# Rebuilding the state-space stage of a hybrid decoder step: exponents from scaled triangles, sample states inside the chunk loop

## The chip, the cores and the metric

The kernel runs on one core of a Trainium2 chip. The core has TensorE (matrix products into PSUM, eight banks of 512 float32 a partition), VectorE, ScalarE and GpSimd (element-wise work), and SyncE, whose queue (SP) issues most transfers. The metric is the device time of one execution in microseconds; the median of three executions counts.

## What is computed

The reference is one inference step of a two-layer decoder trunk, for a prompt of 1024 rows and for 8 samples of 4 rows each, in float32. Layer 0 has a retention and a sparse-attention mixer, layer 1 a pooling and a Mamba-2 (state-space) mixer, and both a SwiGLU. The change lies in the state-space part of layer 1, and there the reference computes, for each chunk of 128 rows and each of 8 heads (64 channels, 128 states, two groups of four heads that share b and c):

```
cs  = cumsum(dt * A)                      # over the chunk's rows
lm  = exp(cs[i] - cs[j])  where j <= i, else 0
sc  = (c[i] . b[j]) * lm * dt[j]
y   = sc @ x + (c[i] . h) * exp(cs[i])
h   = h * exp(cs[-1]) + sum_j b[j] x[j] exp(cs[-1] - cs[j]) dt[j]
```

h runs on from chunk to chunk. Then `y = (y + d_skip * x) * silu(z)`, an RMS norm over each of the two groups of 256 channels, and a gain. For the samples the same is done on one chunk of 4 rows each, with a given old state each (512 x 128 numbers); the new states are outputs, and so is the prompt's last one. The pooling mixer's small product (`pool_w`) falls into the same stage.

## The kernel before, in words

The whole step is a chain of stages with a barrier between any two. `stage_odd` prepares layer 1's projections (`stage_odd_project`) and then calls `stage_ssd`, the only function that the change touches; the output projection follows behind a barrier. Everything in `stage_ssd` is written out by hand for each engine: the order of the instructions is the order in the code, and an engine waits at counters (semaphores) that others raise.

There are nine tiles (`TILES`): eight chunks of the prompt (`SMP` = 8) and one with the 32 sample rows (`rows(c)` gives 128 or 32). The stage runs in this order.

- **Head.** TensorE makes cumulative sums in five small products (L3006 to L3011), and once more by head as rows, which VectorE splits into a high and a low part (L3197, L3201). ScalarE takes exponentials of them (L3137 to L3140). `mix` (L3029, L3031) is the pooling product, four tiles, which ScalarE scales out of PSUM (L3145). Then each of the 8 samples' old states (loaded by L2944, two buffers) is turned by four TensorE transposes (L3044) and copied to `hs` by VectorE (L3210). Only then does `sums(0)` begin.
- **Chunk loop.** `sums(c + 1)` puts cs[i] of eight heads and the causal mask into PSUM by six products (L3060 with the mask, L3062 with the two diagonal tables `dgh`, `dgl`, 8 rows, that GpSimd's `diagonal` builds at L2977). ScalarE takes eight exponentials with the bias -cs[j] (L3155). `pairs` (L3070) makes c . b, and VectorE's `weight` (L3227) multiplies it in. TensorE multiplies c with the state (L3087), makes the state's update (L3091) and, with 64 columns a head, sc @ x (L3104). VectorE scales x by dt (L3217), updates the state (L3238, L3239), puts y together (L3247 to L3254), multiplies it by silu(z) (L3255) and sums its squares (L3258). GpSimd scales x for the update (L2986) and by the skip (L3000).
- **Samples.** In the ninth turn the old states are multiplied with c of the samples in 32 instructions (L3098). Behind the loop each sample goes through a chain of its own: VectorE masks x to one sample (L3264) and decays the state (L3266), TensorE makes the update (L3116), VectorE adds (L3268), TensorE turns the result (L3123), ScalarE copies it (L3165), SP stores it (L2950).
- **Norm.** VectorE and ScalarE make the root (L3270, L3167; ScalarE loads another function table for it), VectorE scales nine tiles (L3275), TensorE turns each (L3130), ScalarE copies each out in four pieces with the gain (L3171).

SP's queue issues the small loads, the eight state loads, then the reload of the residual `xt` (L2946, eight pieces of 528 KB), then the state stores.

## Time and profile before

| | us |
|---|---|
| median of three executions | 2999.56 (2996.31 to 3002.37) |
| the profiled execution, its own time | 2997.13 |
| its span, first to last instruction | 2995.4 |
| state-space stage in it | 1921.2 to 2098.7 |
| mean granted clock of TensorE | 0.964 |

Times inside the span count from its first instruction. Engines are PE (TensorE), PEld (its weight loads), DVE (VectorE), ACT (ScalarE), POOL (GpSimd). A float32 product is two PE instructions. The granted clock is given as a share of 2.4 GHz. In a timeline row, "x6" joins neighbours of one kind, and what stands in brackets is the idle time before it and what ended that. Ends of PE instructions are modelled, so that from the start of one to the start of the next is the safer measure where work follows at once.

### The profile page before, as it was taken

The numbers are of one execution on the slowest core, as the hardware profiler recorded it, in microseconds if no ns is written. First come the engines' busy times: TensorE is split into PE (matmuls) and PEld (weight loads), VectorE is DVE, ScalarE is ACT, GpSimd is POOL, SyncE is SP. The second block draws the span as 40 slices with busy tenths as digits, with TensorE's granted clock in tenths as the row PEclk, the third lists the DMA queues.
The fourth block names the chain that finished last, engine by engine and source line by source line (L and its number), as shares of the span: only waits on it lengthen the run. The fifth ranks groups of instructions, "written<-read, shape, count | busy, mean of one in ns | idle before, by whom it ended". The sixth has DMA issues, their size and how long they took to land. (4 is left out here: it accounts for less than half of the span.)

```text
span 2995.4 us, 39248 instructions
## 1 busy us (share of the span) xinstructions
PE 2842.6 (95%) x16521; PEld 2613.5 (87%) x16521; DVE 1511.2 (50%) x1989; ACT 713.4 (24%) x1335; POOL 357.5 (12%) x343
## 2 busy tenths in 40 slices
PE   6989999988889999999999999887899999999998
PEld 6967787766389999999999999754899999999998
DVE  4589887874035333333433675375353333334344
ACT  4433232543132111111111322222321111111110
POOL 2357134131300000000000000060000000000000
PEclk8999999999999999999999999966999999999999
DMA  5024354041341112111111211111211121111111
GB/s 179 16 84 123 110 145 140 21 150 33 109 129 36 43 43 62 45 42 42 42 42 57 84 42 47 35 67 32 71 36 43 43 63 43 43 43 43 43 57 59
DMA packets 226321, 193.55 MB, mean 65 GB/s; under 512 B 23067, under 2 KB 185135, under 8 KB 226025
## 3 DMA queue, kind: packets, MB, share of 16 engines
q1 hardware_dynamic: 218577, 168.94, 18.9%
q0 software_dynamic: 7584, 22.30, 2.3%
q8 instruction: 121, 1.98, 0.3%
q14 instruction: 39, 0.32, 0.0%
HBM read 155.33 MB, written 35.73 MB: 64 GB/s over the span
## 5 line engine op out<-in xcount | busy, mean ns | idle before, releaser
L2239 DVE TENSOR_TENSOR xt<-ps,xt 128x1056 f32<-128x1056 f32 x176 | 220.9, 1256 | 185.5 <-PE ps L1973 185.5
L2084 PE MATMUL ps<-ffn_high,f_whG 128*128 128x352 f32 x1056 | 228.6, 324 | 4.9 <-PEq L1801 3.5
L2084 PE MATMUL ps<-ffn_high,f_whU 128*128 128x352 f32 x1056 | 228.4, 324 | 0.0
L2084 PE MATMUL ps<-ffn_high,f_wlU 128*128 128x352 f32 x1056 | 227.6, 323 | 0.0
L2084 PE MATMUL ps<-ffn_high,f_wlG 128*128 128x352 f32 x1056 | 227.5, 323 | 0.0
L2084 PE MATMUL ps<-ffn_low,f_whU 128*128 128x352 f32 x1056 | 227.4, 323 | 0.0
L2084 PE MATMUL ps<-ffn_low,f_whG 128*128 128x352 f32 x1056 | 225.3, 323 | 0.0
L1121 PE MATMUL ps<-pe_wh,even_high 128*128 128x512 f32 (+1 forms) x504 | 204.8, 406 | 12.1 <-POOL pe_wl L822 12.1
L1973 PE MATMUL ps<-f_hidh,f_whD 128*128 128x352 f32 x960 | 207.8, 324 | 0.6 <-DVE xt L2239 0.6
L1973 PE MATMUL ps<-f_hidh,f_wlD 128*128 128x352 f32 x960 | 206.9, 323 | 0.0
L1973 PE MATMUL ps<-f_hidl,f_whD 128*128 128x352 f32 x960 | 206.7, 323 | 0.0
L1122 PE MATMUL ps<-pe_wl,even_high 128*128 128x512 f32 (+1 forms) x504 | 199.9, 397 | 0.0
L1123 PE MATMUL ps<-pe_wh,even_low 128*128 128x512 f32 (+1 forms) x504 | 199.1, 395 | 0.0
L2084 PEld LDWEIGHTS ps<-ffn_high,f_whG 128*128 128x128 f32 x1056 | 179.7, 189 | 6.0 <-issue 6.0
L2084 PEld LDWEIGHTS ps<-ffn_high,f_wlU 128*128 128x128 f32 x1056 | 181.3, 188 | 0.0
L2084 PEld LDWEIGHTS ps<-ffn_high,f_wlG 128*128 128x128 f32 x1056 | 181.2, 188 | 0.0
L2084 PEld LDWEIGHTS ps<-ffn_high,f_whU 128*128 128x128 f32 x1056 | 179.9, 189 | 0.0
L2084 PEld LDWEIGHTS ps<-ffn_low,f_whU 128*128 128x128 f32 x1056 | 179.3, 188 | 0.0
L2084 PEld LDWEIGHTS ps<-ffn_low,f_whG 128*128 128x128 f32 x1056 | 178.9, 188 | 0.0
L678 DVE MAX8 pe_best<-score 128x8 f32<-128x512 f32 (+5 forms) x192 | 171.0, 891 | 5.4
L686 DVE MATCH_REPLACE8 score<-pe_best,score 128x512 f32<-128x512 f32 (+5 forms) x192 | 168.2, 876 | 0.0
L1973 PEld LDWEIGHTS ps<-f_hidh,f_wlD 128*128 128x128 f32 x960 | 164.9, 188 | 0.0
(515 smaller groups left out, 5033.2 us busy)
## 6 DMA issues: line engine op xcount, KB each, us to landing
pe_raw<-in_w_in_even_dram SPq DMA_DIRECT2D x56, 256.0 KB, 3.3
ht_even<-in_w_gate_dram SPq DMA_DIRECT2D x22, 512.0 KB, 5.1
ht_even<-in_w_up_dram SPq DMA_DIRECT2D x22, 512.0 KB, 6.3
ht_even<-in_w_down_dram SPq DMA_DIRECT2D x22, 512.0 KB, 3.9
ht_odd<-in_w_gate_dram SPq DMA_DIRECT2D x22, 512.0 KB, 5.1
ht_odd<-in_w_up_dram SPq DMA_DIRECT2D x22, 512.0 KB, 5.9
ht_odd<-in_w_down_dram SPq DMA_DIRECT2D x22, 512.0 KB, 3.9
xt_spill<-xt SPq DMA_DIRECT2D x16, 528.0 KB, 6.2
```

Source lines behind the costliest of these rows:

```text
L678: dve.max(top, area).then_inc(found, 1)
L686: dve.match_replace(area, top, area, TAKEN).then_inc(replaced, 1)
L1121: pe.matmul(to, high, wh[:, s % WS, :], start=(k == 0), stop=False)
L1122: pe.matmul(to, high, wl[:, s % WS, :], start=False, stop=False)
L1123: last = pe.matmul(to, low, wh[:, s % WS, :], start=False, stop=(k == KD - 1))
L1973: last = pe.matmul(g.ps[0:out_rows, b0 + c, 0:THIRD], lhs, rhs[:, c * THIRD:(c + 1) * THIRD], start=(first and n == 0), stop=(final and n ...
L2084: last = pe.matmul(g.ps[:, (0 if kind == "G" else 3) + c, 0:THIRD], lhs[kind][:, k * P:(k + 1) * P], rhs[:, k, c * THIRD:(c + 1) * THIRD], ...
L2239: dve.tensor_tensor(xv, g.ps[:, 3 * (m % 2):3 * (m % 2) + 3, 0:THIRD], xv, ALU.add).then_inc(added, 1)
```

## The change

The exponents are made in another way. For each head ScalarE scales a table of ones on and above the diagonal (`upper`, 128 x 128) by a[j] (`ramps`, two halves of four heads); one float32 product with a table of ones then gives cs[i] for all rows, added to the mask's product in the same bank (`sums`). The head sums, their split, the diagonal tables and GpSimd's work on them go. `sums(0)` and the first exponentials stand ahead of the pooling product.

The samples move into the chunk loop, sample c with chunk c. TensorE turns the old state in (`turn_in`), VectorE decays it from PSUM into `hn`, ScalarE copies it to `hs`; TensorE makes the sample's update from rows that GpSimd has masked once for all samples (`bz`), VectorE adds it, and in the next turn TensorE turns the new state out (`turn_out`), ScalarE copies it, SP stores it. The sample product of the ninth turn stays.

Scaling x by dt moves from VectorE to GpSimd (`scale_steps`), which also adds the state's part to the skip's (`joined`). VectorE multiplies y by the gate; the squares move to ScalarE. `pairs(c + 1)` moves behind the 64-column products. The gain is loaded as 128 equal rows and goes into the norm's VectorE instruction (two of 256 columns a tile instead of one of 512), so that ScalarE copies each turned tile out in one piece. SP issues two state loads, the gain and `xt` first, and the other loads and the stores by turns.

The lines that go stand in the listing above; here are those that come, with what stays around them.

```diff
+ramp = turned_off[:, 2 * SH * P:3 * SH * P].rearrange("p (s h i) -> p s h i", s=2, h=SH // 2)
+hn = turned_off[:, 3 * SH * P:4 * SH * P].rearrange("p (s n) -> p s n", s=2)
...
 @block.sync
+    load(0)
+    load(1)
+    sp.dma_start(gains[:, :], g.ins["ssm_norm"][0].partition_broadcast(P)).then_inc(small_in, 16)
     for k in range(KD):
         sp.dma_start(g.xt[:, k, :], g.xt_spill[:, k, :]).then_inc(x_in, 16)
+    for c in range(NB):
+        if c >= 1:
+            store(c - 1)
+        if c + 2 < NB:
+            sp.wait_ge(st_turned, c + 1)
+            load(c + 2)
+    store(NB - 1)
+    store(NB)
...
 @block.gpsimd
+    scale_steps(0)
     pool.wait_ge(w_ready, 1)
+    scale_ends(0)
+    pool.tensor_tensor(heads(xws[:, :]), heads(g.xtm[0:NS, SMP, :]), spread(wend[0:NS, SMP, :], 1, SP),
+                       ALU.mult).then_inc(s_xw, 1)
+    skip(0)
+    pool.wait_ge(mixed, 4)
+    pool.tensor_tensor(bz, spread(g.btm[0:NS, SMP, :], 0, NB), spread(g.c("seq_of")[0:NS, :], 1, 2 * SN), ALU.mult
+                       ).then_inc(s_split, 1)
     for c in range(TILES):
         n = rows(c)
+        if c + 1 < SMP:
+            scale_ends(c + 1)
         if c + 1 < TILES:
+            scale_steps(c + 1)
+        if c >= 1:
+            pool.wait_ge(carried, c)
+            pool.wait_ge(skipped, c + 1)
+            pool.tensor_tensor(g.xtm[0:n, c, :], g.xtm[0:n, c, :], t1[0:n, :], ALU.add).then_inc(joined, 1)
+        if c + 1 < TILES:
+            skip(c + 1)
+        if c < 2:
+            pool.tensor_tensor(cz[:, c, :, :], spread(g.xb[:, CT + c, SEQ:T], 0, NB),
+                               g.c("col_seq").rearrange("p (b t) -> p b t", b=NB), ALU.mult).then_inc(s_laid, 1)
...
 @block.tensor
+    def sums(c):
+        n = rows(c)
+        for half in range(2):
+            pe.wait_ge(ramped, 2 * c + half + 1)
+            if c >= 1:
+                pe.wait_ge(decay, 2 * c + half - 1)
+            to = g.ps[0:n, half, 0:4 * n]
+            pe.matmul(to, causalr[:, :] if c < SMP else newr[:, :], spread(identr[0:n, 0:n], 0, 4),
+                      start=True, stop=False)
+            pe.matmul(to, g.c("ones")[0:n, 0:n], ramp[0:n, half, :, 0:n], start=False, stop=True
+                      ).then_inc(spread_done, 1)
...
+    def update_sample(b):
+        if b >= 1:
+            pe.wait_ge(o_copied, b)
+        else:
+            pe.wait_ge(s_split, 1)
+            pe.wait_ge(s_xw, 1)
+        for q in range(2):
+            last = pe.matmul(g.ps[:, 7, q * 256:(q + 1) * 256], bz[:, b, q * P:(q + 1) * P],
+                             xws[:, q * 256:(q + 1) * 256], start=True, stop=True)
+        last.then_inc(s_up, 1)
+    def turn_out(b):
+        pe.wait_ge(s_new, b + 1)
+        for m in range(4):
+            last = pe.transpose(g.ps[:, 7, m * P:(m + 1) * P], hn[:, b % 2, m * P:(m + 1) * P], ident)
+        last.then_inc(o_turned, 1)
+    pe.wait_ge(tables_ready, 1)
     sums(0)
+    for m in range(4):
+        mix(m)
+    pe.wait_ge(mix_placed, 3)
...
     for c in range(TILES):
         n = rows(c)
         if c + 1 < TILES:
             sums(c + 1)
         if c >= 1:
+            turn_out(c - 1)
         if c < SMP:
+            turn_in(c)
             if c >= 1:
+                pe.wait_ge(state, c)
+                if c >= 2:
+                    pe.wait_ge(carried, c - 1)
                 for q in range(2):
+                    last = pe.matmul(g.ps[:, 4, q * 256:(q + 1) * 256], g.xb[:, CT + q, cols],
+                                     h0[:, q * 256:(q + 1) * 256], start=True, stop=True)
+                last.then_inc(crossed, 1)
             pe.wait_ge(xs_w, c + 1)
             for q in range(2):
                 last = pe.matmul(g.ps[:, 5, q * 256:(q + 1) * 256], g.btm[:, c, q * P:(q + 1) * P],
                                  xw[:, c % 2, q * 256:(q + 1) * 256], start=True, stop=True)
             last.then_inc(updated, 1)
+            update_sample(c)
         else:
             pe.wait_ge(s_laid, 2)
+            pe.wait_ge(st_placed, NB)
+            pe.wait_ge(carried, c - 1)
             for q in range(2):
                 for b in range(NB):
+                    last = pe.matmul(g.ps[0:NS, 4, q * 256:(q + 1) * 256], cz[:, q, b, :],
+                                     hs[:, b, q * 256:(q + 1) * 256], start=(b == 0), stop=(b == NB - 1))
+            last.then_inc(crossed, 1)
+            pe.wait_ge(state, SMP)
+            for m in range(4):
+                last = pe.transpose(g.ps[:, 6, m * P:(m + 1) * P], h0[:, m * P:(m + 1) * P], ident)
+            last.then_inc(o_turned, 1)
         pe.wait_ge(weighted, c + 1)
+        pe.wait_ge(xs, c + 1)
+        if c >= 1:
+            pe.wait_ge(y_sum, c)
         for h in range(SH):
             last = pe.matmul(g.ps[0:n, 3, h * SP:(h + 1) * SP], ee[0:n, c % 2, h, 0:n],
                              xd[0:n, c % 2, h * SP:(h + 1) * SP], start=True, stop=True)
         last.then_inc(made, 1)
+        if c + 1 < TILES:
+            pairs(c + 1)
...
 @block.scalar
+    def ramps(c):
+        n = rows(c)
+        steps = g.c("upper") if c < SMP else g.c("upper_s")[0:NS, :]
+        for half in range(2):
+            if c >= 1:
+                act.wait_ge(spread_done, 2 * c + half - 1)
+            for h in range(4):
+                col = 4 * half + h
+                last = act.activation(ramp[0:n, half, h, 0:n], steps, ACT.Copy, scale=a[0:n, c, col:col + 1])
+            last.then_inc(ramped, 1)
+    def decays(c):
+        n = rows(c)
+        if c >= 2:
+            act.wait_ge(made, c - 1)
+        for half in range(2):
+            act.wait_ge(spread_done, 2 * c + half + 1)
+            for h in range(4):
+                col = 4 * half + h
+                last = act.activation(ee[0:n, c % 2, col, 0:n], g.ps[0:n, half, h * n:(h + 1) * n], ACT.Exp,
+                                      bias=ncs[0:n, c, col:col + 1])
+            last.then_inc(decay, 1)
+    def copy_out(n):
+        act.wait_ge(o_turned, n + 1)
+        if n >= 2:
+            act.wait_ge(o_stored[n % 2], 16 * (n // 2))
+        act.copy(nat_out[:, n % 2, :], g.ps[:, 7 if n < NB else 6, :]).then_inc(o_copied, 1)
+    def squares(c):
+        act.wait_ge(gated, c + 1)
+        for q in range(2):
+            part = slice(q * 256, (q + 1) * 256)
+            last = act.activation(g.z[:, c, part], g.xtm[:, c, part], ACT.Square,
+                                  accum_out=rs[:, 2 * c + q:2 * c + q + 1])
+        last.then_inc(squared, 1)
+    ramps(0)
     act.wait_ge(cum_ready, 1)
     act.activation(ex[:, :, :], cs[:, :, :], ACT.Exp)
     act.activation(wend[:, :, :], wend[:, :, :], ACT.Exp)
     act.activation(eend[:, :, :], eend[:, :, :], ACT.Exp)
     act.activation(eend_s[:, :, :], eend_s[:, :, :], ACT.Exp).then_inc(powers, 1)
+    act.wait_ge(negative, 1)
+    decays(0)
     act.wait_ge(mix_in, 32)
     for m in range(4):
         act.wait_ge(mixed, m + 1)
         b0 = (2, 5)[m % 2]
         act.activation(g.ht[:, m, :].rearrange("p (c n) -> p c n", c=3), g.ps[:, b0:b0 + 3, 0:THIRD], ACT.Copy,
                        scale=pool_scale[:, m:m + 1]).then_inc(mix_placed, 1)
+    ramps(1)
     for c in range(TILES):
+        if c >= 1:
+            copy_out(c - 1)
+        if c + 1 < TILES:
+            decays(c + 1)
+        if c < SMP:
+            act.wait_ge(st_scaled, c + 1)
+            act.copy(hs[:, c, :], g.ps[:, 6, :]).then_inc(st_placed, 1)
+        if c + 2 < TILES:
+            ramps(c + 2)
+        if c >= 1:
+            squares(c - 1)
+    copy_out(NB)
+    squares(TILES - 1)
     act.wait_ge(rms, 1)
     act.activation(rs[:, :], rs[:, :], ACT.Sqrt).then_inc(root, 1)
     for t in range(TILES):
         act.wait_ge(y_turned, t + 1)
+        act.copy(g.ht[:, 4:8, t * P:t * P + rows(t)],
+                 g.ps[:, 2 + t % 2, :].rearrange("p (k i) -> p k i", k=4)[:, :, 0:rows(t)]).then_inc(y_placed, 1)
...
 @block.vector
+    def weight(c):
         n = rows(c)
+        dve.wait_ge(decay, 2 * c + 2)
         dve.wait_ge(products, c + 1)
         ev = ee[0:n, c % 2, :, 0:n].rearrange("p (a h) i -> p a h i", a=2)
         bc = g.ps[0:n, 2, 0:256].rearrange("p (q i) -> p q i", q=2)[:, :, 0:n]
         dve.tensor_tensor(ev, ev, spread(bc, 1, 4), ALU.mult).then_inc(weighted, 1)
     weight(0)
     for c in range(TILES):
         n = rows(c)
+        if c >= 1:
+            dve.wait_ge(crossed, c)
+            if c >= 2:
+                dve.wait_ge(joined, c - 1)
+            dve.tensor_tensor(heads(t1[0:n, :]), heads(g.ps[0:n, 4, :]), spread(ex[0:n, c, :], 1, SP), ALU.mult
+                              ).then_inc(carried, 1)
         if c < SMP:
+            dve.wait_ge(st_turned, c + 1)
+            if c >= 2:
+                dve.wait_ge(o_turned, c - 1)
+            dve.tensor_tensor(heads(hn[:, c % 2, :]), heads(g.ps[:, 6, :]), spread(eend_s[:, c, :], 1, SP), ALU.mult
+                              ).then_inc(st_scaled, 1)
             dve.wait_ge(updated, c + 1)
             if c >= 1:
                 link(dve.tensor_tensor(heads(h0[:, :]), heads(h0[:, :]), spread(eend[:, c, :], 1, SP), ALU.mult))
                 dve.tensor_tensor(h0[:, :], g.ps[:, 5, :], h0[:, :], ALU.add).then_inc(state, 1)
             else:
                 dve.tensor_copy(h0[:, :], g.ps[:, 5, :]).then_inc(state, 1)
         dve.wait_ge(made, c + 1)
+        if c >= 1:
+            dve.wait_ge(joined, c)
+        else:
+            dve.wait_ge(skipped, 1)
+        dve.tensor_tensor(g.xtm[0:n, c, :], g.ps[0:n, 3, :], g.xtm[0:n, c, :], ALU.add).then_inc(y_sum, 1)
+        if c < SMP:
+            dve.wait_ge(s_up, c + 1)
+            dve.wait_ge(st_scaled, c + 1)
+            dve.tensor_tensor(hn[:, c % 2, :], g.ps[:, 7, :], hn[:, c % 2, :], ALU.add).then_inc(s_new, 1)
         if c + 1 < TILES:
             weight(c + 1)
+        dve.wait_ge(y_sum, c + 1)
+        dve.tensor_tensor(g.xtm[:, c, :], g.xtm[:, c, :], g.z[:, c, :], ALU.mult).then_inc(gated, 1)
+    dve.wait_ge(squared, TILES)
     dve.tensor_scalar(rs[:, :], rs[:, :], 1.0 / 256, EPS, ALU.mult, ALU.add).then_inc(rms, 1)
     dve.wait_ge(root, 1)
     link(dve.reciprocal(rs[:, :], rs[:, :]))
+    dve.wait_ge(small_in, 16)
     for c in range(TILES):
+        for q in range(2):
+            part = slice(q * 256, (q + 1) * 256)
+            last = dve.scalar_tensor_tensor(out=g.xtm[:, c, part], in0=g.xtm[:, c, part],
+                                            scalar=rs[:, 2 * c + q:2 * c + q + 1], in1=gains[:, part],
+                                            op0=ALU.mult, op1=ALU.mult)
+        last.then_inc(normed, 1)
```

## Rows read from the trace of the kernel before

**Rows 1.** The page, part 1: busy time and share of the span, by engine.
```profile
PE 2842.6 (95%) x16521; PEld 2613.5 (87%) x16521; DVE 1511.2 (50%) x1989; ACT 713.4 (24%) x1335; POOL 357.5 (12%) x343
```

**Rows 2.** Busy time by stretch: PE, PEld, DVE, ACT, POOL, then PEclk, DMA share, GB/s.
```profile
1961.40:1981.00 19.60, 19.54 (x57) 14.12 (x57) 10.63 (x12) 4.34 (x16) 13.48 (x11) 0.50 0.05 20
1961.40:2040.10 78.70, 67.45 (x268) 51.22 (x269) 64.83 (x89) 16.66 (x64) 47.64 (x32) 0.70 0.01 5
2040.10:2048.80 8.70, 8.67 (x52) 4.77 (x52) 2.61 (x7) 0.00 (x0) 0.00 (x0) 1.00 0.01 2
2048.80:2084.90 36.10, 24.89 (x64) 14.92 (x64) 16.57 (x33) 5.28 (x10) 0.00 (x0) 0.55 0.20 58
```

**Rows 3.** Timeline of TensorE, head of the stage: start us, us, engine, line, what.
```profile
1922.41 3.08 PE L3014 MATMUL ps<-cst,od_a 128*8 128x128 f32 x16
...
1929.42 3.78 PE L3029 MATMUL ps<-od_up,sd_pool_w 128*128 128x352 f32 x6 [3.72 <-DVE sd_t L3204]
...
1935.19 1.97 PE L3029 MATMUL ps<-od_up,sd_pool_w 128*128 128x352 f32 x6
...
1938.95 0.31 PE L3031 MATMUL ps<-od_us,sd_pool_w 128*128 128x32 f32 x2
...
1961.46 0.80 PE L3060 MATMUL ps<-sd_ident,sd_causal 128*128 128x512 f32 x1 [2.72 <-POOL sd_diag_low L2977]
```

**Rows 4.** Timeline of TensorE where the granted clock was 1.00.
```profile
1939.09 0.63 PE L3044 MATMUL ps<-cst,sd_nat 128*128 128x128 f32 x4
...
1998.35 0.61 PE L3070 MATMUL ps<-od_xb 128*128 128x128 f32 x4
1998.80 1.90 PE L3104 MATMUL ps<-sd_xd,od_xb 128*128 128x64 f32 x16
...
2000.50 0.47 PE L3060 MATMUL ps<-sd_ident,sd_causal 128*128 128x512 f32 x1
...
2000.91 0.49 PE L3062 MATMUL ps<-sd_diag_high,sd_ones 8*128 8x512 f32 x1
...
2003.95 1.14 PE L3087 MATMUL ps<-sd_h,od_xb 128*128 128x256 f32 x4 [1.24 <-DVE sd_t L3249]
```

**Rows 5.** Timeline of TensorE where the granted clock was 0.50.
```profile
1944.02 1.11 PE L3044 MATMUL ps<-cst,sd_nat 128*128 128x128 f32 x4 [1.00 <-DMA sd_nat<-in_state_ssm_dram]
...
1965.21 2.08 PE L3091 MATMUL ps<-sd_xw,od_btm 128*128 128x256 f32 x4
...
1967.08 1.06 PE L3070 MATMUL ps<-od_xb 128*128 128x128 f32 x4
...
1967.93 3.52 PE L3104 MATMUL ps<-sd_xd,od_xb 128*128 128x64 f32 x16
...
1971.20 0.77 PE L3060 MATMUL ps<-sd_ident,sd_causal 128*128 128x512 f32 x1
...
1971.91 0.79 PE L3062 MATMUL ps<-sd_diag_high,sd_ones 8*128 8x512 f32 x1
```

**Rows 6.** The loop's other engines: timeline rows, a group, single lines (ns min/median/max).
```profile
2002.76 2.17 ACT L3155 ACTIVATE od_xb<-ps,sd_ncs 128x128 f32<-128x128 f32 x8 [8.09 <-PE ps L3062]
...
L3165 ACT COPY sd_nat<-ps 128x512 f32<-128x512 f32 x9 | 5.3, 585 | 47.7 <-PE ps L3123 30.8 <-PE ps L3110 16.9
...
L3255 DVE TENSOR_TENSOR od_xtm<-od_xtm,od_z x9: 691/693/2269, 1974.1 to 2050.4; 128x512 f32<-128x512 f32 x9
...
1977.30 3.26 DVE L3217 TENSOR_TENSOR sd_xd<-od_xtm,od_dt 128x512 f32<-128x512 f32 x1
...
L2986 POOL TENSOR_TENSOR sd_xw<-od_xtm,sd_wend x9: 1032/1480/1541, 1933.1 to 2026.8; 128x512 f32<-128x512 f32 x8, 32x512 f32<-32x512 f32 x1
```

**Rows 7.** Timeline of the stage's tail, TensorE and ScalarE.
```profile
2040.12 7.07 PE L3098 MATMUL ps<-ht_odd,sd_cz 128*32 128x256 f32 x32 [1.87 <-issue]
...
2084.88 1.28 ACT L3167 ACT_TABLE_LOAD   x1
...
2095.86 2.88 ACT L3171 ACTIVATE ht_odd<-ps,sd_gains 128x128 f32<-128x128 f32 x12 [0.23 <-PE ps L3130]
```

More of the change, by code:

```diff
@@ L2883, in stage_ssd @@
     cum, cum_ready, powers = g.sem("sd_cum"), g.sem("sd_cum_ready"), g.sem("sd_powers")
[L2884 to L2891 removed]
+    ramped, spread_done, decay, weighted = (g.sem(f"sd_{n}") for n in ("ramped", "spread", "decay", "weighted"))
+    xs, xs_w, skipped = g.sem("sd_xs"), g.sem("sd_xs_w"), g.sem("sd_skipped")
+    crossed, carried, joined, y_sum, gated, squared = (g.sem(f"sd_{n}") for n in
+                                                       ("crossed", "carried", "joined", "y_sum", "gated", "squared"))
+    made, products, updated, state, chain = (g.sem(f"sd_{n}") for n in ("made", "products", "updated", "state", "chain"))
+    st_in, st_turned, st_scaled, st_placed = (g.slot_sems("sd_st_in", 2), g.sem("sd_st_turned"), g.sem("sd_st_scaled"),
+                                              g.sem("sd_st_placed"))
+    s_laid, s_split, s_xw, s_up, s_new = (g.sem(f"sd_s_{n}") for n in ("laid", "split", "xw", "up", "new"))
+    tables_ready, negative, w_ready = g.sem("sd_tables"), g.sem("sd_negative"), g.sem("sd_w_ready")
     o_turned, o_copied, o_stored = g.sem("sd_o_turned"), g.sem("sd_o_copied"), g.slot_sems("sd_o_stored", 2)
@@ L2904, in stage_ssd @@
         pool_scale = g.room(st, "sd_pool_scale", [P, 4])
-        turned_off = g.xb[:, 0:BT, :].rearrange("p m n -> p (m n)")
-        ee = turned_off[:, 0:2 * SH * P].rearrange("p (s h i) -> p s h i", s=2, h=SH)
-        csth, cstl = (g.over(f"sd_cst_{part}", "od_xb", 2 * SH * P + n * T, [SH, T], F32R)
-                      for n, part in enumerate(("high", "low")))
-        dgh = g.room(st, "sd_diag_high", [SH, SH, P], F32R)
-        dgl = g.room(st, "sd_diag_low", [SH, SH, P], F32R)
-        onesr = g.room(st, "sd_ones", [SH, P], F32R)
         identr = g.room(st, "sd_ident", [P, P], F32R)
@@ L2965, in _ @@
             pool.tensor_copy(newr[:, :], g.c("new_ok")[0:NS, :]).then_inc(tables_ready, 1)
-            for q in range(2):
-                pool.tensor_tensor(cz[:, q, :, :], spread(g.xb[:, CT + q, SEQ:T], 0, NB),
-                                   g.c("col_seq").rearrange("p (b t) -> p b t", b=NB), ALU.mult).then_inc(s_laid, 1)
-            pool.wait_ge(cum_split, 1)
-            own = ident[0:SH, 0:SH]
-            def diagonal(c):
-                n = rows(c)
-                if c >= 1:
-                    pool.wait_ge(spread_done, c)
-                for to, part in ((dgh, csth), (dgl, cstl)):
-                    last = pool.tensor_tensor(to[:, :, 0:n], spread(part[:, c * P:c * P + n].bitcast(F32), 0, SH),
-                                              spread(own, 1, n), ALU.mult)
-                last.then_inc(diag_made, 1)
@@ L3169, in _ @@
                 act.wait_ge(y_turned, t + 1)
-                for m in range(4):
-                    last = act.activation(g.ht[:, 4 + m, t * P:t * P + rows(t)], g.ps[:, 2 + t % 2, m * P:m * P + rows(t)],
-                                          ACT.Copy, scale=gains[:, m:m + 1])
-                last.then_inc(y_placed, 1)
+                act.copy(g.ht[:, 4:8, t * P:t * P + rows(t)],
+                         g.ps[:, 2 + t % 2, :].rearrange("p (k i) -> p k i", k=4)[:, :, 0:rows(t)]).then_inc(y_placed, 1)
         @block.vector
@@ L3253, in _ @@
-                dve.wait_ge(skipped, c + 1)
-                link(dve.tensor_tensor(g.xtm[0:n, c, :], g.xtm[0:n, c, :], t1[0:n, :], ALU.add))
-                link(dve.tensor_tensor(g.xtm[:, c, :], g.xtm[:, c, :], g.z[:, c, :], ALU.mult))
-                for q in range(2):
-                    part = slice(q * 256, (q + 1) * 256)
-                    last = dve.tensor_tensor_reduce(g.z[:, c, part], g.xtm[:, c, part], g.xtm[:, c, part], 1.0, 0.0,
-                                                    ALU.mult, ALU.add, rs[:, 2 * c + q:2 * c + q + 1])
@@ L3260, in _ @@
-                link(last)
-            for b in range(NB):
-                if b >= 2:
-                    dve.wait_ge(s_up, b - 1)
-                dve.tensor_scalar(xd[0:NS, b % 2, :], xw[0:NS, SMP % 2, :], g.c("seq_of")[0:NS, b:b + 1], None, ALU.mult
-                                  ).then_inc(s_xw, 1)
-                link(dve.tensor_tensor(heads(hs[:, b, :]), heads(hs[:, b, :]), spread(eend_s[:, b, :], 1, SP), ALU.mult))
-                dve.wait_ge(s_up, b + 1)
-                dve.tensor_tensor(hs[:, b, :], g.ps[:, b % 2, :], hs[:, b, :], ALU.add).then_inc(s_new, 1)
+                dve.wait_ge(y_sum, c + 1)
```

223 lines of the change are left out of this document (62 added, 161 removed).

## The prediction

> **What bounds the kernel now.** I began with the page: TensorE is busy for 95% of the span [rows 1], but the shares in slices dip where the state-space stage lies, so I cut that stage (1921.2 to 2098.7 us, 178 us of 2995) into stretches. In the chunk loop (1961.4 to 2040.1, eight chunk periods of 9.83 us) TensorE works 67.5 of 78.7 us and VectorE 64.8, at a mean granted clock of 0.70, that is, full (2.4 GHz) for 0.4 of the time and half (1.2 GHz) for 0.6 [rows 2]. The product of the sample rows with the eight old states runs at the full clock; behind it lie 36 us in which eight sample states go one after the other through TensorE, VectorE, TensorE and ScalarE, each waiting for the one before, and VectorE works less than half of them [rows 2]. The timeline then shows what comes ahead of the loop: the pooling product ends at 1939.26, and only at 1961.46 do the second chunk's exponents begin, because eight old states are loaded, turned and copied first, and the first chunk's exponents follow alone [rows 3]. So the stage has a serial head (40 us to 1961.46), a loop, and a serial tail (58.6 us from 2040.12). The change takes work out of head and tail and puts all of it into the loop.
>
> **The loop's new period, TensorE.** Per chunk TensorE now issues, in this order: exponents, two halves of one fp32r product of 512 columns and one fp32 product of 512 columns; four transposes of a new sample state out; four of an old one in; the chunk's product with the state; its update; the sample's update; eight 64-column products; two 128-column products. Prices are start to start where the next work follows at once. At full clock [rows 4]: fp32r 0.41 (2000.50 to 2000.91). The fp32 product of 512 columns isn't in the stage; the pooling row has six instructions of 352 columns in 1.97 us, two to a product [rows 3], so 2 x 0.328 x 512/352 = 0.96. Exponents: 2 x (0.41 + 0.96) = 2.7. Transposes 2 x 0.63 = 1.3. Three pairs of 256-column products at 1.14 = 3.4. The 64-column ones 1.70 (1998.80 to 2000.50), the last two 0.45. Sum 9.6 us. At half clock [rows 5]: fp32r 0.71, fp32 2 x 0.63 x 512/352 = 1.83 by the first pooling row [rows 3], exponents 5.1; transposes 2.2; 1.87 twice and 2.08; 3.27; 0.85. Sum 17.2, or 18.1 with durations in place of start-to-start times.
>
> **The other engines in the loop.** ScalarE: sixteen small activations at 0.27 (eight took 2.17), two copies at 0.585, two squares at no more than that each: 6.7 us [rows 6]. Its chain (turned state, copy, exponentials, copy, ramps, and then TensorE's next exponents) closes in 0.6 + 2.2 + 0.6 + 2.2 = 5.6 us after the turning out at 3.4 us, 9.0 in all: under 9.6, with little to spare. VectorE: five operations of 512 with PSUM at 0.69, the weighting (1024, twice that) and two products of SBUF operands, 0.69 alone: 6.2 us. GpSimd, which gives up the diagonals and gets the step scaling and one addition: four operations at up to 1.48, 5.9 us [rows 6]. The new waits queue little: TensorE's turning out waits for VectorE's addition of 1.4 us after the 64-column products and comes 2.7 us behind them; its sample update waits for a ScalarE copy issued 3 us earlier. SP's queue gets the xt reload ahead of the third sample state and stores between the later loads; a state is loaded some two periods before it is turned, and that hides it. If that cover fell, a load would show as a TensorE wait on the state. So TensorE bounds the loop.
>
> **Clock.** The first 19.6 us of the present loop had TensorE busy throughout and still 0.50 [rows 2]; later it rose, and fell where TensorE stood idle. The new loop has no such gaps by the sum above, and its exponents use 128 rows where the old ones used 8; fp32 products on 128 rows were granted full clock: the sample product stands at 1.00 [rows 2], and the pooling row falls from 3.78 to 1.97 us within 6 us of its start [rows 3]. Nearest to that I take four fifths of the time at full: 1/(0.8/9.6 + 0.2/17.2) = 10.5 us a period; bounds 9.6 and 13 (0.4 and 0.6 as now). The Trainium skill, "TensorE: Matmul & The Clock Gate", section "HAM oscillation — how this bites in real kernels", says that gaps between bursts bring the clock down and that feeding TensorE without them keeps it up. By that alone the period would be 9.6 and the time 2940; the row of 19.6 us at 0.50 speaks against so simple a reading.
>
> **The sum, part by part.**
> - Head. The head sums, their split on VectorE and the eight serial turnings go. After the five small products (by 1922.41) the first exponents take 5.1 at half clock, pooling some 9 (9.84 now, 7.8 at full clock): 1936.5. ScalarE's fourth copy (1056 columns, 1.2 by the row of 512) and four ramps (1.1) come before the next exponents: 1938.8 against 1961.46. Minus 22.6; bounds 19 and 25. GpSimd's spread of the sample rows (2048 elements, 4 to 6 us by 512 in 1.03 to 1.48) starts with the pooling's end and is done before TensorE wants it.
> - Loop. Eight periods; the last has short exponents (minus 2.1), the first turns nothing out and has no product with a state (minus 1.6), and before the sample product one state is still turned (plus 2.0): 8p - 1.7 = 82.3 at p = 10.5 against 78.7. Plus 3.6.
> - Tail. From 2040.12 to the last copy (2095.86 + 2.88 = 2098.74) it is 58.6 us [rows 7]. Now: product 7.1, VectorE 0.7, GpSimd's addition 1.5, VectorE 1.4, two squares 1.2, mean 0.2, then from the table load on. That stretch took 13.9 (2084.88 to 2098.74) with four copies a tile on ScalarE; now one copy a tile, but two VectorE instructions of 256 with the gain: 12.9, between 11 and 14. Sum 25.0. Minus 33.6; bounds 31 and 36.
> Together minus 52.6. The profiled execution took 2997.13, of which 1.7 lie around its span, and stands 2.4 below the median of 2999.56; 2997.13 - 52.6 + 2.4 = 2947. In general the time is 2863 + 8p.
>
> **Rivals.**
> - **The clock stays as it is.** 0.70 as in the present loop gives p = 13.0 and 2967. For it: the same small 64-column products and transposes, which stand at 0.50 in a busy stretch [rows 2, 5]. Against: far fewer idle gaps. Chance 0.17.
> - **VectorE becomes the bound.** Its two products of SBUF operands ran 0.69 to 2.27 us, a like one 3.26 beside GpSimd [rows 6]; GpSimd works in more of the period now. At 3.26 each VectorE needs 3.5 + 1.4 + 6.5 = 11.4, and the time is 2954. The Trainium skill, "GPSIMD Engine Reference", section "Key points", states that GpSimd shares its SBUF interfaces with VectorE and contends with instructions of two SBUF inputs; the spread of that row agrees. Against: most are short, and operations with a PSUM operand, five of eight, are not named by it. Chance 0.13.
> - **The denser loop runs at half clock throughout, and the time is longer.** One mechanism, in the chunk loop: all the sample work adds TensorE time there, at double price. At 17.2 us a period it breaks even (2863 + 8 x 17.2 = 3001); above some 17.8 it is slower, and at 18.1 it is 3008. For it: 19.6 us at 0.50 while busy. Against: that stretch ended, and the pooling product, the work nearest to the new exponents, got the full clock [rows 3]. Chance 0.08, a quarter of it inside no change.
>
> **How the numbers follow.** The forecast, TensorE-bound at a mostly full clock, has 0.62, and 2947 is its time. The range goes from p = 9.6 (2940) with the best head and tail bounds partly taken, 2930, to the clock rival with a little of the worse ones, 2971; 3001 and more is left out. A measurement of this kernel tells some 0.2% (6 us) from no change. Faster: 0.62 + 0.17 + 0.13 = 0.92; same 0.02; slower 0.06.
>
> **What would show it.** In the new profile: the second exponents near 1939, the sample product near 2021, the stage's end near 2046; chunk periods of 10 to 11 us with TensorE busy for over 90% of them and a granted clock over 0.85; the stretch of serial sample states gone. A period above 12 with the clock near 0.7 is the first rival, VectorE busy to the brim with TensorE waiting the second, 0.50 and 17 us the third. It would be wrong if the loop waited on something I priced as hidden: ScalarE's chain of 9.0 us, or a state load.

## The result, and the profile after

The changed kernel takes 2926.67 us (median of four runs, 2922.24 to 2929.05), the kernel before in the same comparison 2998.36: ratio 0.9758, 95% interval 0.974 to 0.9775. That is 71.7 us less, where 52.6 were forecast; 2926.67 lies just below the range (2930 to 2971). The profiled execution took 2928.93.

Part 1 of the page, beside [rows 1]:

```profile
PE 2803.9 (96%) x16503; PEld 2590.1 (88%) x16503; DVE 1467.7 (50%) x1923; ACT 740.6 (25%) x1424; POOL 345.4 (12%) x342
```

TensorE's share hardly moves; the stage has to be read. It runs from the first of the five small products at 1925.60 to the end of the last copy at 2031.24: 105.6 us, where it was 177.5. Its stretches, in the columns of [rows 2]:

```profile
1925.50:1931.90 6.40, 6.30 (x16) 3.88 (x17) 1.17 (x8) 5.58 (x17) 3.50 (x9) 0.50 0.71 163
1931.90:1940.00 8.10, 8.10 (x35) 5.67 (x34) 0.00 (x0) 4.65 (x8) 1.57 (x3) 0.99 1.01 397
1942.20:1945.70 3.50, 3.43 (x5) 1.84 (x6) 0.00 (x0) 2.07 (x9) 3.42 (x4) 0.51 0.17 69
1942.20:2009.40 67.20, 65.99 (x364) 49.61 (x364) 47.30 (x62) 47.21 (x168) 37.83 (x33) 0.97 0.19 55
2009.40:2016.50 7.10, 7.10 (x35) 3.46 (x33) 0.32 (x1) 1.39 (x5) 0.00 (x0) 1.00 0.12 37
2021.00:2031.30 10.30, 6.53 (x36) 4.92 (x36) 7.65 (x20) 6.32 (x12) 0.00 (x0) 0.68 0.00 1
```

The loop (fourth row) is 67.2 us against 78.7, though it now holds all the sample work; TensorE works 66.0 of them at a clock of 0.97, and only the first 3.5 us stand at half. TensorE's timeline, answering to [rows 3, 4, 7]: the second exponents, one whole period, the sample product and what follows it.

```profile
1942.27 0.80 PE L3048 MATMUL ps<-sd_ident,sd_causal 128*128 128x512 f32 x1 [1.88 <-ACT od_xb L3176]
...
1956.90 2.00 PE L3150 MATMUL ps<-sd_xd,od_xb 128*128 128x64 f32 x16
1958.74 0.66 PE L3072 MATMUL ps<-od_xb 128*128 128x128 f32 x4
1959.16 0.48 PE L3048 MATMUL ps<-sd_ident,sd_causal 128*128 128x512 f32 x1
1959.47 1.02 PE L3050 MATMUL ps<-od_xb,cst 128*128 128x512 f32 x2
1959.93 0.80 PE L3048 MATMUL ps<-sd_ident,sd_causal 128*128 128x512 f32 x1
1960.57 1.02 PE L3050 MATMUL ps<-od_xb,cst 128*128 128x512 f32 x2
1961.42 0.60 PE L3100 MATMUL ps<-cst,od_xb 128*128 128x128 f32 x4
1961.86 0.60 PE L3083 MATMUL ps<-cst,sd_nat 128*128 128x128 f32 x4
1962.30 1.03 PE L3123 MATMUL ps<-sd_h,od_xb 128*128 128x256 f32 x4
1963.16 1.03 PE L3128 MATMUL ps<-sd_xw,od_btm 128*128 128x256 f32 x4
1964.12 1.12 PE L3093 MATMUL ps<-sd_xws,od_up 32*128 32x256 f32 x4
1965.17 2.00 PE L3150 MATMUL ps<-sd_xd,od_xb 128*128 128x64 f32 x16
...
2009.45 7.09 PE L3138 MATMUL ps<-ht_odd,sd_cz 128*32 128x256 f32 x32
...
2023.85 4.37 PE L3161 MATMUL ps<-cst,od_xtm 128*128 128x128 f32 x20 [5.71 <-DVE od_xtm L3317]
```

From 1956.90 to 1965.17 is one period: 8.27 us, without a bracket, so TensorE waits for nothing. Start to start: 64-column products 1.84, pairs 0.42, exponents 2.26, turning out 0.44, in 0.44, product with the state 0.86, update 0.96, sample update 1.05. The waits of the other engines (1950 to 2005; us in all, times, longest) say the same: it is they that wait for TensorE, 8.8 us in seven periods on VectorE (1.3 each) and 14.4 on ScalarE (2.1 each).

```profile
ACT od_up L3196 <- PE ps L3100: 14.4, 7, 3.3
DVE sd_t L3280 <- PE ps L3123: 8.8, 7, 1.4
```

By stretch (second exponents and sample product as marks):

| stretch | before | forecast | after |
|---|---|---|---|
| head | 40.2 | 17.6 | 16.7 |
| loop | 78.7 | 82.3 | 67.2 |
| tail | 58.6 | 25.0 | 21.8 |

Head and tail came as forecast, within 1 and 3 us. The loop is 15 us shorter than forecast, and became shorter instead of longer.

### The profile page after: what moved, and what is told of

Its sections match the earlier page's. It is cut to its first block and busy times, and to the rows that moved or that the text cites. A ratio compares the mean times of both kernels' runs of the same rounds, so it can differ in the third digit from the quotient of the medians.

```text
span 2927.1 us, 39257 instructions
## 1 busy us (share of the span) xinstructions
PE 2803.9 (96%) x16503; PEld 2590.1 (88%) x16503; DVE 1467.7 (50%) x1923; ACT 740.6 (25%) x1424; POOL 345.4 (12%) x342
```

## The experiments

Two questions stood open. First, what sets the loop's period: TensorE, as forecast, or another engine that ends just as late? Second, why was the full clock granted nearly throughout: because TensorE had no gaps (theory G), or because the exponents' products now have 128 rows in place of 8 (theory R)? Where one execution is told of, its stage is compared, since what lies ahead of the stage varies by some 8 us between executions (its start lies between 1917.6 and 1925.6). The runs without a ratio are one execution each, to be held against the changed kernel's 2922 to 2929.

**One more VectorE operation, and four.** In the loop of the changed kernel (L3305), with k = 1 and, chained, k = 4:

```
+ if c < SMP:
+     for k in range(1):
+         dve.tensor_tensor(t2[:, k, :], g.z[:, c, :], g.z[:, c, :], ALU.mult)
  dve.wait_ge(y_sum, c + 1)
  dve.tensor_tensor(g.xtm[:, c, :], g.xtm[:, c, :], g.z[:, c, :], ALU.mult).then_inc(gated, 1)
```

> The changed kernel with one VectorE operation of 128x512 on two SBUF operands added per chunk (into a scratch tile, ahead of the product with the gate), 0.7 to 1.4 us. VectorE is busy 6.29 of a period of 8.27 us now. TensorE sets the period: it stays at 8.2 to 8.4 and the time within 3 us. VectorE's chain sets it (its weighting feeds TensorE's 64-column products): each period grows by 0.7 to 1.4, to 9.0 or more, and the time by 5 to 11 us.

> The changed kernel with four such VectorE operations per chunk, one after the other, 0.7 to 1.4 us each: VectorE's share of a period goes from 6.29 to 9.1 (at 0.7) or 11.8 (at 1.4), over TensorE's 8.27, so TensorE gets gaps of 0.8 to 3.5 us in each period, and it is the 64-column products that wait. Theory G (gaps bring the granted clock down): the loop's clock falls from 0.97 to under 0.85, and TensorE's instructions take longer each, so that the period passes VectorE's own 9.1 to 11.8. Theory N (such gaps cost no clock): the clock stays over 0.9 and the period is VectorE's sum, the time up by 7 us (at 0.7) to 28 us (at 1.4).

A period with one more, then one with four more:

```profile
1951.42:1959.69 8.27, 8.27 (x49) 6.29 (x48) 6.89 (x10) 6.35 (x23) 5.41 (x6) 1.00 0.23 65
```
```profile
1980.40:1989.45 9.05, 8.62 (x47) 6.29 (x47) 8.88 (x13) 6.39 (x23) 4.72 (x5) 1.00 0.21 60
```

With one, VectorE's busy time (third figure) rises from 6.29 to 6.89 and the period stays 8.27; the time was 2924.79. With four, VectorE is busy 8.88 of 9.05: now it is the bound, some 0.8 us above TensorE's own sum, and the time was 2932.72. It is not the 64-column products that wait but the exponents, for ScalarE's triangles (0.45 us); these come behind a copy that itself waits 1.6 us for VectorE. The forecast's rival was a real wall, one that this kernel doesn't reach. TensorE's waits in these periods (0.4 us each) cost no clock: it stays at 1.00.

**One more TensorE product per chunk**, the update made twice into the same place (L3128):

```
+ for q in range(2):
+     last = pe.matmul(g.ps[:, 5, q * 256:(q + 1) * 256], g.btm[:, c, q * P:(q + 1) * P],
+                      xw[:, c % 2, q * 256:(q + 1) * 256], start=True, stop=True)
```

> The changed kernel with the chunk's update (four fp32 instructions of 256 columns) made twice on TensorE, into the same place, in each of the eight chunks. Start to start the update takes 0.96 us at full clock. TensorE sets the period (no gap shows in the changed kernel's 8.27 us): each period grows by 0.9 to 1.0, to about 9.2, and the time by 7 to 8 us. Something else sets it: the period stays under 8.7 and the time within 4 us.

```profile
1957.32:1966.45 9.13, 9.13 (x53) 7.05 (x52) 5.85 (x9) 6.34 (x24) 5.13 (x6) 1.00 0.21 59
```

The period is 9.13, 0.86 more, and the time 2935.40. With the runs before, where more work on VectorE left the period as it was, this shows that TensorE sets it.

**The step scaling back on VectorE** (the same operation issued by `dve` behind the product with the gate, and not by `pool`):

> The changed kernel with the scaling by the step sizes (one operation of 128x512 on two SBUF operands per chunk) put back from GpSimd to VectorE, behind the product with the gate. VectorE has 8.27 - 6.29 = 1.98 us free in a period, and the operation takes 0.7 to 1.4. TensorE sets the period: 8.2 to 8.4, the time within 3 us of the changed kernel, and moving this operation was worth nothing here. VectorE is close enough to the path: the period is 8.6 or more and the time 3 to 10 us longer.

```profile
1959.22:1967.49 8.27, 8.27 (x50) 6.30 (x48) 6.20 (x10) 6.36 (x23) 3.74 (x3) 1.00 0.22 64
```

The period is 8.27 again (2924.44 us): this engine move was worth nothing. VectorE has one operation more and is not busier (6.20), because its scaling of the state takes 0.68 here instead of 1.38 beside the busier GpSimd.

**128 rows in the kernel before.** Its two spread tables and the ones got 128 rows, the added ones zero:

```
- dgh = g.room(st, "sd_diag_high", [SH, SH, P], F32R)
+ dgh = g.room(st, "sd_diag_high", [P, SH, P], F32R)     (dgl and onesr alike)
...
+ pool.memset(dgh[:, :, :].bitcast(F32), 0.0).then_inc(zeroed, 1)
```

> The kernel before, with one thing changed: the two tables that its exponent products spread over the triangle have 128 rows in place of 8, the added rows zero, so that each of these products works on 128 rows; their number, their columns and the waits stay. In the kernel before, the first 19.6 us of the chunk loop stood at a granted clock of 0.50 with TensorE busy throughout, and the whole loop at 0.70; in the changed kernel the loop stands at 0.97. Theory R, it was the 8-row products that kept the clock low: the first stretch rises from 0.50 to near 1.00, the loop from 0.70 to over 0.9, and its 78.7 us fall by 10 us or more. Theory G, it was the idle time of TensorE (78.7 - 67.5 = 11.2 us of the loop) and what went before: the clock of the loop stays at 0.65 to 0.75 and its length within 2 us of 78.7.

From the second exponents on (the first 7.3 us and the rest of the loop), and four rows of the timeline:

```profile
1960.20:1967.50 7.30, 7.28 (x30) 6.37 (x31) 1.21 (x2) 2.17 (x8) 6.68 (x5) 0.59 0.31 125
1967.50:2032.10 64.60, 44.17 (x240) 37.04 (x240) 61.05 (x87) 14.49 (x56) 40.32 (x27) 0.89 0.00 1
```
```profile
1968.06 0.39 PE L3065 MATMUL ps<-sd_diag_low,sd_ones 128*128 128x512 f32 x1
1968.29 0.40 PE L3063 MATMUL ps<-sd_ident,sd_causal 128*128 128x512 f32 x1
...
1980.16 2.04 PE L3090 MATMUL ps<-sd_h,od_xb 128*128 128x256 f32 x4 [4.86 <-DVE sd_t L3252]
...
1989.03 1.10 PE L3090 MATMUL ps<-sd_h,od_xb 128*128 128x256 f32 x4 [1.79 <-DVE sd_t L3252]
```

The stretch at half clock shrank from 19.6 us to about 6 (1960.2 to 1966.1), and the rest of the loop has 0.89 where the second part of the old one had 0.77: theory R's direction, though not 0.9 and more for the whole loop (the two rows make 0.86: 7.3 us at 0.59 and 64.6 at 0.89). From second exponents to sample product it is 71.9 us against 78.7, 6.8 less and not 10, since something else is the bound now: VectorE is busy 61.05 of 64.60 us, and TensorE waits up to 4.9 us for it (third row). The time was 2989.48, beside 3000.94 of the kernel before. So with a clock nearer to full the old loop is VectorE's, not TensorE's, which the forecast had not seen.

The rest of the loop also shows what went with a fall of the clock. Here it fell to half at TensorE's three waits of 3.9 to 4.9 us (behind the one of 4.86 a group of four takes 2.04 us), and not at the four of 0.6 to 1.9 us (behind the one of 1.79 such a group takes 1.10). In the kernel before, with 8 rows, it fell within 1 us of each of the six waits after 1981, and these were of 0.6 to 2.6 us (once, at 2022.0, it fell 0.4 us ahead of the wait, among the 8-row products):

```profile
1984.77 2.04 PE L3087 MATMUL ps<-sd_h,od_xb 128*128 128x256 f32 x4 [0.70 <-DVE sd_t L3249]
```

In these two executions, then, 8-row products with short waits went with falls that 128-row products with such waits did not show.

**8 rows in the changed kernel.** In the exponents the fp32 product is replaced by two fp32r products of 8 rows on a table of zeros; the sums inside the exponents are left out, and the offsets have their sign turned.

```
- pe.matmul(to, g.c("ones")[0:n, 0:n], ramp[0:n, half, :, 0:n], start=False, stop=True)
+ pe.matmul(to, onesr[:, 0:n], dgz[:, :, 0:n], start=False, stop=False)
+ pe.matmul(to, onesr[:, 0:n], dgz[:, :, 0:n], start=False, stop=True)
```

> The changed kernel, with the fp32 product of 128 rows in the exponents replaced by two fp32r products of 8 rows, as the kernel before has them, on a table of zeros (the sums inside the exponents are left out; the offsets have their sign turned so that values stay finite). By the row of 0.42 a product at full clock this takes 2 x (0.42 + 0.42 + 0.42) = 2.5 us a chunk in place of 2.26, so TensorE stays without gaps. Theory R (rows): the clock of the loop falls from 0.97 towards 0.70, and a period goes from 8.27 to 12 or more, the whole time up by 25 us or more. Theory G (gaps): the clock stays over 0.9, a period is 8.3 to 8.7, and the whole time is within 5 us of the changed kernel's.

```profile
1941.00:1957.00 16.00, 16.00 (x50) 11.70 (x49) 4.84 (x7) 6.34 (x21) 4.22 (x5) 0.50 0.14 40
1957.00:2011.40 54.40, 52.86 (x307) 39.78 (x306) 42.06 (x56) 38.17 (x137) 30.74 (x26) 0.99 0.18 52
```

Neither theory holds alone. For 16 us TensorE is busy without a break and stands at 0.50, against 3.5 us in the changed kernel; then the full clock comes, and stays with the same 8-row products (periods of 8.2 us, 0.99). Ahead of that stretch the clock was full too: it fell at 1941.0, behind a wait of 1.87 us and one set of 8-row products. From 1958.1 on it stayed full through five more such sets. The changed kernel waits 1.88 us at the same place. In eight profiles with that wait and 128 rows (the kernel itself twice, and the runs with more VectorE or TensorE work, the step scaling, the gain and the split exponents) the clock stood at half behind it for some 3.4 us in three and not at all in five. So 16 us is outside what 128 rows gave there, though it is one execution. The loop is 73.2 us against 67.2, with periods as long: some 6 us in this execution went with the 8 rows, all of it by the later rise. The time is 2930.96, 4 to 6 above the changed kernel's medians. Why the rise comes when it does is open.

**The sample states outside the loop again**: `turn_in` for all eight ahead of it; behind it `update_sample`, VectorE's scaling and addition, `turn_out` and the copy, one state after the other.

> The changed kernel with the sample states taken out of the chunk loop again: all eight are turned in ahead of it, and scaled, updated, turned out and stored one after the other behind it, as the kernel before does; everything else stays as changed. If TensorE sets the period, it loses 0.44 + 0.44 + 1.05 = 1.93 us, and is 6.3 (loop shorter by 15); if VectorE or ScalarE set it, it stays over 7. The head should grow by 10 to 14 us (eight states turned one after the other took some 14 in the kernel before), the tail by 33 to 36. Sum, if TensorE sets the period: slower than the changed kernel by 28 to 36 us; that would be the worth of the sample states' move, and the rest of the 72 us, 36 to 44, that of the new exponents, the chain of the norm and the engine moves.

```profile
1967.58:1973.72 6.14, 6.14 (x38) 4.89 (x36) 5.53 (x7) 5.29 (x22) 5.87 (x6) 1.00 0.01 3
```

The period is 6.14, 2.13 less (1.93 expected); the loop is 48.5 us (1954.80 to 2003.26), 18.7 less. The head is 33.4 us, 16.7 more (10 to 14 expected), the tail 57.1, 35.3 more. The time is 2959.80: 33 us over the changed kernel, inside the forecast of this run. So the move of the sample states is worth some 33 of the 72 us; the other edits together have the rest, if the two simply add up, which no run shows.

**The gain back on ScalarE**: four copies of 128 columns with a scale to a tile, as before, in place of one.

> The changed kernel with the gain of the norm put back on ScalarE (four copies of 128 columns with a scale to a tile, in place of one of 512, and one VectorE operation to a tile in place of two with the gain), as the kernel before has it. From the table load to the end of the stage the changed kernel takes 10.2 us, the kernel before 13.9. If the copies bound that stretch, it goes back to 13 to 14 us and the time up by 3 to 4; if VectorE or TensorE bounds it, it stays within 1 us of 10.2.

```profile
2018.00 1.28 ACT L3238 ACT_TABLE_LOAD   x1 [0.29 <-DVE sd_rs L3314]
...
2028.96 2.88 ACT L3242 ACTIVATE ht_odd<-ps,sd_gains 128x128 f32<-128x128 f32 x12 [0.23 <-PE ps L3162]
```

From 2018.00 to 2031.84 it is 13.8 us, as in the kernel before (13.9), against 10.2: the copies bounded this stretch, and their replacement gave 3.7 us. The time is 2930.66, 4 to 6 above the changed kernel's medians (3 to 4 expected).

**A better version: head and tail overlapped.** Three edits, the arithmetic unchanged: the second chunk's triangles are scaled between ScalarE's copies of the pooling product; the final state and the last sample state are turned out in the middle of the sample product; and the norm of the first eight tiles begins beside it. With this go an early load of the root's function table and four PSUM banks in place of two for the turned tiles.

```
+ if m < 2:
+     ramps(1, (m,))
...
+ if c + 1 == TILES - 1:
+     act.activation(warm[:, :], g.c("ones")[:, 0:1], ACT.Sqrt)
...
+ if c == SMP:
+     dve.wait_ge(squared, SMP)
+     mean(slice(0, 2 * SMP))
+     dve.wait_ge(root, 1)
+     link(dve.reciprocal(rs[:, 0:2 * SMP], rs[:, 0:2 * SMP]))
+     for t in range(4):
+         norm(t)
```

> The changed kernel as it is, for comparison with the next runs on the same chip: 2924 to 2930 us, a ratio to the kernel before near 0.976.

> The changed kernel with its head and tail rearranged, nothing else. Head: the four and four triangles of the second chunk are scaled between ScalarE's copies of the pooling product, so that TensorE does not wait 1.88 us for them. Tail: the root's table is loaded behind the last exponentials (1.28 us off the path); the final state and the last sample state are turned out in the middle of the sample product; the root and the norm of the first eight tiles run beside the sample product and the sample rows' last steps, so that behind these only the ninth tile's norm is left. The norm's 7.2 us on VectorE and the 1.28 of the table load were on the path; the ScalarE copies (nine at 0.58) and VectorE's rest should end some 7 us earlier. Theory, that these stretches are serial and were on the path: 7 to 9 us shorter than the changed kernel. Rival, that the tail is bounded by the sum of TensorE's or ScalarE's work, or that what starts earlier slows the sample product: less than 4 us.

By the median of five executions each, the changed kernel took 2924.69 (ratio 0.9748, 0.9734 to 0.9761) and this one 2915.93 (0.9719, 0.9706 to 0.9732), beside 3000.52 before. Its loop, and the stretch behind its sample product's end, to compare with the fourth and last rows of the changed kernel's stretches; then the second exponents in the repeat of the changed kernel:

```profile
1932.90:1996.60 63.70, 63.70 (x363) 48.39 (x363) 46.71 (x60) 48.29 (x166) 39.89 (x33) 1.00 0.25 77
...
2004.90:2015.40 10.50, 6.55 (x52) 4.97 (x50) 9.12 (x20) 5.34 (x14) 1.44 (x1) 0.89 0.00 1
```
```profile
1933.78 0.50 PE L3048 MATMUL ps<-sd_ident,sd_causal 128*128 128x512 f32 x1 [1.88 <-ACT od_xb L3176]
```

The wait of 1.88 us ahead of the second exponents is gone, and the loop is 63.7 us at 1.00. That no stretch at its start stands at half can't be put down to the missing wait: the repeat of the changed kernel has the wait and goes on at full clock behind it (0.50 us where the first profile has 0.80; loop 66.1 us at 0.99). The head is 14.0 us (1918.94 to 1932.97) against 16.7, and from the sample product's start to the last copy it is 18.7 us (1996.62 to 2015.33) against 21.8, or 24.6 in the repeat, whose sample product stood partly at half clock. The stage is 96.4 us against 105.6, and the medians differ by 8.8: inside the 7 to 9 expected.

**The exponents split in fp32r** (high part on ScalarE, low part on GpSimd), alone and with the overlapped version:

```
- pe.matmul(to, g.c("ones")[0:n, 0:n], ramp[0:n, half, :, 0:n], start=False, stop=True)
+ pe.matmul(to, onesr[0:n, 0:n], ramp[0:n, half, :, 0:n], start=False, stop=False)
+ pe.matmul(to, onesr[0:n, 0:n], ramp_low[0:n, half, :, 0:n], start=False, stop=True)
...
+ pool.tensor_tensor(ramp_low[...], spread(steps, 0, SH), spread(al[0:n, c, :], 1, n), ALU.mult)
```

> The changed kernel with the fp32 product of 128 rows in the exponents replaced by two fp32r products of 128 rows, of a high and a low part of the scaled triangles; ScalarE makes the high part as now, GpSimd the low part in one operation of 128x1024 per chunk (1.3 us per 512 by the rows of the changed kernel, so 2.6, on top of 4.7). In the run with 128-row tables such a product of 512 columns took 0.23 us start to start at full clock, so a chunk's exponents go from 2.27 to 6 x 0.23 = 1.4 and TensorE's sum for a period to 7.4. GpSimd's would be 7.3, VectorE's 6.3, ScalarE's 6.4. TensorE sets the period: 7.4 to 7.6, the time 5 to 7 us shorter than the changed kernel's. GpSimd takes over (or holds VectorE up): 8 or more, no gain or a loss.

> Both edits together: the exponents from a high and a low part in fp32r (with the low part on GpSimd), and the rearranged head and tail. The split alone brought the loop from 67.2 to 64.0 us, with periods near 7.75 in which VectorE is busy 95% of the time. If the two are independent, the time is that of the run with the rearranged head and tail minus 1 to 4 us. If GpSimd's longer work holds up VectorE in the tail too, no gain over it.

Four periods of the first, by busy time; then the group of VectorE's product with the gate in it (1950 to 1984), and the same group in the changed kernel (1956 to 1990):

```profile
1953.28:1984.29 31.01, 30.75 (x187) 24.98 (x186) 29.46 (x33) 25.42 (x89) 27.32 (x22) 1.00 0.24 69
```
```profile
L3333 DVE TENSOR_TENSOR od_xtm<-od_xtm,od_z 128x512 f32<-128x512 f32 x4 | 8.3, 2064 | 0.0
```
```profile
L3307 DVE TENSOR_TENSOR od_xtm<-od_xtm,od_z 128x512 f32<-128x512 f32 x4 | 2.7, 682 | 0.0
```

The period is 7.75 (31.01 / 4), not 7.4: VectorE, busy 29.46 of 31.01, takes over, because its product of two SBUF operands takes 2064 ns beside GpSimd's long operation, where it took 682. TensorE's weight loads wait for ScalarE's triangles (1.5 us in the four periods), and these come behind a copy that waits for VectorE (2.4 us). The Trainium skill, "GPSIMD Engine Reference", section "Key points", says that GpSimd shares its SBUF interfaces with VectorE and contends with instructions of two SBUF inputs; these two rows agree. The time was 2924.93 alone; with the overlapped version it was 2921.22 (2913.58 to 2922.83; ratio 0.9726, 0.9713 to 0.9739), no gain over 2915.93 (2912.54 to 2918.34). The profile of the two together shows where a gain can go:

```profile
1948.82 7.52 DVE L3347 TENSOR_TENSOR sd_h<-sd_h,sd_eend 128x512 f32<-128x512 f32 x1
1948.99 1.26 POOL L3042 TENSOR_TENSOR od_xtm<-od_xtm,sd_t 128x512 f32<-128x512 f32 x1
...
1953.91 1.88 POOL L2997 TENSOR_TENSOR sd_ramp_low<-cst,sd_al 128x1024 fp32r<-128x1024 f32 x1
...
1958.32 1.12 PE L3123 MATMUL ps<-cst,od_xb 128*128 128x128 f32 x4 [5.01 <-DVE od_xb L3362]
```

VectorE's scaling of the state, 1.37 or 1.38 us in the other six chunks of this loop, took 7.52: GpSimd ran six operations without a break beside it (1948.99 to 1955.79), and it ended 0.55 us behind the last. TensorE waited 5.01 us, the clock stood at half from 1955.3 to 1962.2, and the loop took 68.2 us where the overlapped version has 63.7.

## Why the prediction was wrong, point by point

- **The direction and the bound were right.** TensorE bounds the loop (one product more per chunk: 0.86 a period; one VectorE operation more, or one moved there: nothing). The rivals did not occur: the clock did not stay at 0.70, VectorE became the bound only where work was added (four operations more, or GpSimd's long operation beside it), and no period was near 17 us. ScalarE's chain, priced at 9.0 us and named as a risk, did not bind either: the period is 8.27, and ScalarE waits 2.1 us in it.
- **Head: right.** 17.6 us to the second exponents forecast, 16.7 measured; the pooling took 7.7 and not 9, and part of that went in longer small products ahead of it.
- **The step that failed is the loop's price, p = 10.5 us a period, measured 8.27.** In "2863 + 8p" that is 17.8 us, and p = 8.27 gives 2929. (By 8p - 1.7 the loop would be 64.5 us; it is 67.2, and 66.1 in the repeat without the half-clock stretch at its start, so its ends were put some 1.6 too low. Tail and head, 3.2 and 0.9 under the forecast, make up for that.) Two terms were mis-sized. The clock: four fifths of the time at full was assumed, a mean of 0.90, and 0.97 was granted, 1.00 in the period shown; 10.5 - 9.6 = 0.9 a period, 7 us. And the full-clock price, which I took as the floor of the range: 9.6 forecast, 8.27 measured, 1.3 a period, 11 us. Of these, the three pairs of 256-column products were 3.4 and are 0.86 + 0.96 + 1.05 = 2.87, priced by the 1.14 of a row that follows an idle gap; the transposes 1.3 and 0.88, priced by 0.63, the duration of a group; the exponents 2.7 and 2.26. The 64-column products went the other way (1.70 and 1.84). I wrote that prices were start to start, and for the first two and for the exponents' float32 product they were durations, which hold the end of the last instruction that the next one covers: the changed kernel's pooling group of 1.97 us (L3063 at 1933.86) is followed after 1.81 (L3065 at 1935.67), so that 0.96 becomes 0.88. The exponents' fp32r price of 0.41 was start to start, but from a 128-row product that stood among 8-row ones; with 128 rows all round it is 0.23. 2 x (0.23 + 0.88) = 2.2, close to the 2.26.
- **Clock.** The half-clock stretch at the loop's start, which I weighed most, was tied to the 8-row products in part: 16 us in the run that has them, 3.5 in the changed kernel and none in its repeat. So the sentence on 128 rows pointed the right way, and four fifths was too low. The Trainium skill, "TensorE: Matmul & The Clock Gate", section "HAM oscillation — how this bites in real kernels", holds that feeding TensorE without gaps keeps the clock up. The overlapped version (no gap, 1.00) agrees; the 16 us of the 8-row run, busy throughout at 0.50, do not follow from it.
- **Tail: mechanism right, one term too large.** The stretch from the table load on was put at 12.9 (bounds 11 to 14) and took 10.2: VectorE's norm sets its pace (18 instructions, 7.21 us), not ScalarE's copies, as the run with the gain back on ScalarE shows by returning to 13.8.
- **VectorE's chain.** I priced the old loop as TensorE's alone. The run with 128 rows shows that VectorE stood right behind it (61.05 of 64.60 us).

## What to carry to other kernels

Price a dense stretch by the distance between starts of rows that have no idle time before them; the duration of a group, or a group behind a gap, overstates it, here by some 1.1 of 9.6 us a period, and that sum is then no floor for a range. Take the price of a product from a row whose neighbours are those that it will have. Work that waits in a serial chain ahead of or behind a loop is worth moving into it even where it lengthens the bounding engine's period: the sample states take 2.1 us of each period inside (17 us in all), and the time is 33 us longer with them outside. Before an operation is moved to GpSimd, look at which VectorE operations with two SBUF operands will run beside it: moving one gained nothing here, and one more tripled the time of another, and once, behind six GpSimd operations in a row, held a VectorE operation for 7.5 us.

## What the runs showed of the hardware that was not expected

An fp32r product of 512 columns took 0.23 us start to start with 128 rows (1968.06 to 1968.29 in the kernel before with 128 rows), but 0.33 with 8 rows at the same granted clock of 1.00, in the run with 8-row products:

```profile
1978.33 0.49 PE L3054 MATMUL ps<-sd_dgz,sd_ones 8*128 8x512 f32 x1
1978.66 0.39 PE L3055 MATMUL ps<-sd_dgz,sd_ones 8*128 8x512 f32 x1
1978.99 0.50 PE L3052 MATMUL ps<-sd_ident,sd_causal 128*128 128x512 f32 x1
1979.41 0.49 PE L3054 MATMUL ps<-sd_dgz,sd_ones 8*128 8x512 f32 x1
```

The first two are 0.33 apart, the 128-row product between two 8-row ones takes 0.42. Fewer rows were not cheaper but dearer; no run shows why. The Trainium skill, "TensorE: Matmul & The Clock Gate", section "Back-to-back issue gap", gives N/2.4 + 2.5 ns for an isolated product of N columns, which for 512 makes an estimate of 216 ns, and a measured 131 ns for a stream of them. The 0.23 us of the 128-row products agrees with the first, the 8-row ones with neither, and no row here shows the second.

And the same program puts its half-clock stretch in different places: in the execution shown the loop's first 3.5 us stand at 0.51 and the sample product takes 7.09 us; in the repeat the loop stands at 0.99 and the sample product, behind a wait of 1.14 us, takes 9.57.

```profile
1933.70:1999.80 66.10, 64.88 (x364) 49.03 (x364) 47.62 (x62) 47.20 (x168) 37.79 (x33) 0.99 0.20 61
1999.80:2009.40 9.60, 9.60 (x34) 4.26 (x33) 0.00 (x0) 1.39 (x5) 0.00 (x0) 0.73 0.09 27
```
